# Token sides of 264 and 256 columns in place of two halves of 260

## The chip, the cores and the metric

The kernel runs on one core of a Trainium2 chip. The metric is the device time of one execution in microseconds, the median of several runs of the same kernel. TensorE multiplies (its instructions are called PE in the profile, its weight loads PEld), VectorE (DVE) and ScalarE (ACT) work on rows of 128 partitions, GpSimd (POOL) and SyncE (SP) issue DMAs.

## The reference

One decoder layer is applied to 512 prompt tokens and to 8 sample tokens, 520 in all. With D = 2048 and D_FF = 8192:

```python
h = rmsnorm(x, norm_mix_g)
proj = jnp.einsum('btd,de->bte', h, w_in)            # 2048 -> 3072
# RG-LRU branch (causal conv, two gates, a scan) and a pooling branch -> y_mix
x = x + jnp.einsum('bte,ed->btd', y_mix, w_out)      # 2048 -> 2048
h2 = rmsnorm(x, norm_mlp_g)
f = jax.nn.relu(jnp.einsum('btd,df->btf', h2, w_up)) # 2048 -> 8192
x = x + jnp.einsum('btf,fd->btd', f * f, w_down)     # 8192 -> 2048
```

After it stands a last rmsnorm. The outputs are the 520 rows and the new states of the two branches. The MLP (w_up and w_down) is most of the work.

## The kernel before, in words

All matrices are float32, and each operand is split into a high part rounded for TensorE's fast float32 form (F32R) and a low part, the rest. A product is three matmuls: high x high, low tokens x high weights, high tokens x low weights. ScalarE makes the high parts (a copy), VectorE the low parts (a subtraction). A matmul takes a weight tile of 128 x 128 and streams token columns past it; tokens are the columns.

The 520 tokens are split into two halves of HALF = 260: tokens 0 to 259, and 260 to 511 with the 8 samples behind them. Each half has its own PSUM bank.

The run has these stages. (1) The prompt is loaded and turned, and w_in is applied in 12 pairs of output tiles. A pair is 8 units (`unit`, lines 686 to 705) of 24 matmuls: two k positions, two output tiles, three kinds, two halves. The converted weights of units stand in a ring of four. The branches are computed beside it. (2) w_out is applied in 8 pairs of 8 units in the same way (`out_unit`, line 831). While a pair runs, VectorE and ScalarE finish the one before it: `x2_add` (line 1713) adds the residual, which GpSimd's queue brings back from DRAM two pairs ahead (`load_x2`, line 596), `x2_blocks` (line 1125) scales into four blocks, `x2_sums` (line 1725) forms three sums, `forms_high` and `forms_low` split all seven. (3) The MLP.

The MLP multiplies 2 x 2 blocks by the scheme of Strassen and Winograd, 7 products in place of 8. The token side of a pair of feature tiles is two feature tiles by two halves, that is four blocks A11, A21, A12, A22, and from them seven forms: A11, A12, A22, S1 = A21 + A22, S2 = S1 - A11, S3 = A11 - A21, S4 = A12 - S2. The weight side has seven forms too, made as it goes by `block_sums`, `weights_high` and `weights_low` into three slots. `product(m, r)` (line 859) is one of the seven: in the up stage 24 matmuls (8 feature pairs, three kinds), in the down stage three for each of the feature pairs that its segment takes. The products go into four PSUM banks; A12 is added to the bank of A11, S4 to that of S1, A22 to that of S3, and S2 has a bank to itself. `up_copies` (ScalarE) and `up_sums` (VectorE) read the banks and add them to four output blocks; in the up stage `f_squares`, `f_scale` and `f_sums` make relu squared, the norm, and the sums of the next stage, which go to DRAM and come back (`send_f`, `load_f`, `window_high`, `window_low`).

The up stage has 32 pairs of 7 x 24 = 168 matmuls, 5376. The down stage has 48 segments that cover 32 feature pairs for each of 8 output pairs, 256 x 21 = 5376 more. Every one of these 10752 matmuls has 260 columns. Ahead of the MLP stand fillers (`WARM`, line 72: 14 matmuls of 512 and 24 of 128 columns) that keep TensorE at work while the last forms are made.

The order is written out by hand: each engine has one program, and the engines wait for each other by semaphores. VectorE's program is a list of turns, one per product; in a turn it makes a weight sum, the low weights of this product (`weights_low`), then the sums of the products before it (`up_sums`), then `f_scale` and `f_sums`. An operation that depends on the one before it on VectorE waits for it (`step` and `settle`). At the start of the MLP the order is `x2_add`, `x2_sums`, `block_sums`, `weights_low(0)`.

Lines that set the columns:

```python
out = ps[:, bank_at, 0:HALF]                                   # 862, product
mm = pe.matmul(out, w[:, k, :], x[:, form, :], ...)            # 897, product
pe.matmul(out, wh, high[:, k, a * HALF:(a + 1) * HALF], ...)   # 698, unit
```

Of the kernel before, what the change touches and what calls it, by code (L numbers as in the profile page):

```python
# [26 lines left out]
F32 = mybir.dt.float32  # L27
F32R = mybir.dt.float32r
# [4 lines left out]
P = 128  # L33
D = 2048
# [16 lines left out]
HALF_COLS = PROMPT // 2  # L51
FF = 8192
# [19 lines left out]
WARM = 14 * (512,) + 24 * (128,)  # L72
# [71 lines left out]
H_HIGH_AT, H_LOW_AT, WORK_AT, Y_HIGH_AT, Y_LOW_AT = (n * KC * TOK * 4 for n in range(5))  # L144
W_AT = 5 * KC * TOK * 4
# [3 lines left out]
FORM_SET = FORMS * HALF * 4  # L149
PAIR_BYTES = 2 * TOK * 4  # L150
STAGE_AT = 6 * 2 * FORM_SET
# [53 lines left out]
def build(nc, x_prompt, x_sample, state_lru_h, state_conv, state_pool, norm_mix_g, w_in, conv_w, conv_b,  # L205
# [3 lines left out]
    with ExitStack() as ctx:  # L209
# [30 lines left out]

        x2 = [at_byte(f"x2_{b}", STAGE_AT + b * PAIR_BYTES, [P, 2, TOK]) for b in range(2)]
        blocks = at_byte("blocks", STAGE_AT + 2 * PAIR_BYTES, [P, 4, HALF])
        sums = at_byte("sums", AUX_AT + 2 * UNIT * 4, [P, 3, HALF])

        sets = [at_byte(f"forms{o}", o * 2 * FORM_SET, [P, 2, FORMS, HALF], F32R) for o in range(6)]
        late_high, late_low = (at_byte(f"forms67_{part}", at, [P, 2, FORMS, HALF], F32R)
# [13 lines left out]
        parts = at_byte("product_parts", STAGE_AT + 2 * PAIR_BYTES, [P, 4, HALF])  # L260
        p1_copy, p5_copy, p57, u2 = (parts[:, n] for n in range(4))
        f_out = [at_byte(f"f_out{b}", STAGE_AT + b * PAIR_BYTES, [P, 4, HALF]) for b in range(2)]


        even_sums = at_byte("even_sums", AUX_AT + KP * P * 4, [P, 3, HALF])
        odd_sums = at_byte("odd_sums", Y_HIGH_AT + FREE_Y + 2 * ROWS_BYTES, [P, 2, HALF])
        odd_sum = at_byte("odd_sum", Y_LOW_AT + FREE_Y + 2 * ROWS_BYTES, [P, HALF])
        end_sums = at_byte("end_sums", STAGE_AT, [P, 3, HALF])
# [3 lines left out]
        f_forms = [at_byte(f"f_forms{b}", at, [P, 2, FORMS, HALF], F32R) for b, at in ((0, Y_HIGH_AT + FREE_Y), (1, W_AT))]  # L272
        f_forms += sets[1:] + [at_byte("f_forms7", Y_HIGH_AT, [P, 2, FORMS, HALF], F32R)]
# [8 lines left out]
        part_out = [at_byte(f"part_out{b}", Y_LOW_AT + D_ROWS + b * PAIR_BYTES, [P, 4, HALF]) for b in range(2)]  # L282
        f_in1 = at_byte("f_in1", STAGE_AT, [P, FORMS, HALF])
        x3_at = [slot_at[1] + D_SLOT] + [at + b * PAIR_BYTES for at in (Y_HIGH_AT + FREE_Y, W_AT) for b in range(3)] + [STAGE_AT]
        x3 = {n: at_byte(f"x3_{n}", at, [P, 2, TOK]) for n, at in zip(FINALS, x3_at)}
        y_rows = at_byte("y_rows", 2 * FORM_SET, [P, 16, PROMPT])
        rstd = sb("rstd", [P, TOK])
        scratch = sb("scratch", [P, 4, TOK])
        ident = sb("ident", [P, P])
        ones = sb("ones", [P, P])  # L290
# [5 lines left out]
        xs_rows = sb("xs_rows", [P, P])  # L296
# [33 lines left out]
        samples_y, samples_out = xs_rows, xs_t  # L330
        x_t_dram = nc.dram_tensor("x_t_spill", (KC, P, PROMPT), F32).ap()
        sums_dram = nc.dram_tensor("sums_spill", (OUT_PAIRS, P, 4, HALF), F32).ap()
        f_dram = nc.dram_tensor("f_spill", (DOWN_KP, P, FORMS, HALF), F32).ap()
        f_in = [scratch[:].rearrange("p k (a t) -> p (k a) t", a=2)[:, 0:FORMS, :], f_in1[:]]
# [33 lines left out]
        s_hi, s_lo = sem("s_hi"), sem("s_lo")  # L368
# [52 lines left out]
        def slot_of(q):  # L421
            if q < UP_Q:
                return u_high[q % SLOTS][:], u_low[q % SLOTS][:]
            first, end = SEGMENTS[(q - UP_Q) // PRODUCTS][1:]
            return d_high[q % SLOTS][:, 0:end - first, :], d_low[q % SLOTS][:, 0:end - first, :]

# [138 lines left out]
        def _(pool):  # L565
# [119 lines left out]
        def _(pe):  # L685
            def unit(n, j, buf, high, low):
# [4 lines left out]
                for kk in range(2):  # L691
                    k = 2 * j + kk
                    first, last = k == 0, k == KC - 1
                    for t in range(2):
                        wh, wl = (w[:, s, kk, t * P:(t + 1) * P] for w in (w_high, w_low))
                        for a in range(2):
                            out = ps[:, 4 * buf + 2 * t + a, 0:HALF]
                            pe.matmul(out, wh, high[:, k, a * HALF:(a + 1) * HALF], start=first, stop=False)  # L698
                        for a in range(2):
                            out = ps[:, 4 * buf + 2 * t + a, 0:HALF]  # L700
                            pe.matmul(out, wh, low[:, k, a * HALF:(a + 1) * HALF], start=False, stop=False)  # L701
                        for a in range(2):
                            out = ps[:, 4 * buf + 2 * t + a, 0:HALF]
                            mm = pe.matmul(out, wl, high[:, k, a * HALF:(a + 1) * HALF], start=False, stop=last)  # L704
# [67 lines left out]
            for j in range(PAIR_UNITS):  # L772
# [3 lines left out]
                if j == PAIR_UNITS - 1:  # L776
# [4 lines left out]
                    pe.matmul(ps[:, 7, 0:256], ones[:], rstd[:, 0:256], start=True, stop=True)  # L781
                    pe.matmul(ps[:, 7, 256:512], ones[:], rstd[:, 256:512], start=True, stop=True)
                    pe.matmul(ps[:, 4, 504:512], ones[:], rstd[:, 512:520], start=True, stop=True).then_inc(total_ready, 1)
# [47 lines left out]
            def out_unit(o, j, buf):  # L831
                unit(IN_PAIRS + o, j, buf, y_high, y_low)
# [1239 lines left out]
```

## Time and profile before

| | |
|---|---|
| median of 3 runs | 1841.91 us (1840.62 to 1842.90) |
| the profiled execution: span | 1841.4 us; the page gives no other time of it, and the median of the runs lies 0.5 us above this span |
| TensorE busy | 1812.1 us (98%), 15016 matmuls |
| VectorE busy | 1478.1 us (80%) |
| ScalarE busy | 924.6 us (50%) |
| DMA | 288 MB, 157 GB/s in the mean |

The span is the time from the first to the last instruction. A busy time counts an engine as at work while at least one of its instructions runs; matmuls overlap, so the cost of one is read from how many start in a stretch, not from the length of one (283 ns). In the rows "128x260" is partitions by elements, "x8" a count, "[0.64 <-DVE ...]" idle time of the engine before the instruction and who ended it.

### The profile page before, as it was taken

Reading aid. Unit: us, or ns where it says so; the run is one execution under the profiler, and the core shown is the slowest. Engines: PE = TensorE matmul, PEld = TensorE weight load, DVE = VectorE, ACT = ScalarE, POOL = GpSimd, SP = SyncE. Lnnn points to the kernel's source line nnn. Section 1 sums busy time; section 2 is a strip of 40 time slices with the busy share of each in tenths; the row PEclk is TensorE's granted clock in tenths of the full one; section 3 lists DMA queues with packets and bytes.
Section 4 is the critical chain, followed back from the end, with each engine's and each line's share of the span. In section 5 each row is a group of like instructions: output and inputs, shape, how many; then the busy total and the mean of one; then the engine's idle time right before and its main releaser. Section 6 shows DMA issues by size and latency. Waiting matters only on the chain. (4 is left out here: it accounts for less than half of the span.)

```text
span 1841.4 us, 38079 instructions
## 1 busy us (share of the span) xinstructions
PE 1812.1 (98%) x15016; PEld 1805.0 (98%) x15016; DVE 1478.1 (80%) x2039; ACT 924.6 (50%) x1322; POOL 132.9 (7%) x224
## 2 busy tenths in 40 slices
PE   7999999999999999999999999899999999999998
PEld 7999999999999999999999999899999999999998
DVE  7777785545488888888888888899888888889897
ACT  6555533333344454454445445555555555556565
POOL 3000000200000000000000000110000000001100
PEclk9999999999999999999999999999999999999999
DMA  8333333344354444544444452788666776767742
GB/s 275 103 92 91 97 98 93 116 152 139 99 171 148 160 146 163 173 135 156 148 161 146 143 173 90 213 233 238 185 179 179 199 181 181 192 168 206 230 114 93
DMA packets 209979, 288.19 MB, mean 157 GB/s; under 512 B 9437, under 2 KB 186089, under 8 KB 209808
## 3 DMA queue, kind: packets, MB, share of 16 engines
q1 hardware_dynamic: 185552, 186.75, 33.0%
q0 software_dynamic: 23984, 99.19, 18.7%
q8 instruction: 107, 1.75, 0.4%
q14 instruction: 48, 0.39, 0.1%
q10 hardware_dynamic: 288, 0.11, 0.0%
HBM read 222.00 MB, written 64.53 MB: 156 GB/s over the span
## 5 line engine op out<-in xcount | busy, mean ns | idle before, releaser
L897 PE MATMUL ps<-forms,u_high 128*128 128x260 f32 x2688 | 490.4, 282 | 0.7 <-DVE product_parts L1833 0.7
L897 PEld LDWEIGHTS ps<-forms,u_high 128*128 128x128 f32 x2688 | 413.0, 188 | 0.9 <-issue 0.9
L897 PE MATMUL ps<-forms,u_low 128*128 128x260 f32 x1344 | 374.8, 282 | 0.6 <-DVE u_low L1823 0.6
L897 PE MATMUL ps<-forms,d_high 128*128 128x260 f32 x2240 | 373.6, 283 | 1.0 <-DVE product_parts L1833 1.0
L897 PEld LDWEIGHTS ps<-forms,d_high 128*128 128x128 f32 x2240 | 314.4, 188 | 1.2 <-ACT d_high L1180 1.1
L897 PE MATMUL ps<-f_forms,d_high 128*128 128x260 f32 x1344 | 265.4, 283 | 4.2 <-ACT d_high L1180 1.6
L897 PEld LDWEIGHTS ps<-forms,u_low 128*128 128x128 f32 x1344 | 250.7, 188 | 0.8 <-DVE u_low L1823 0.8
L1363 DVE TENSOR_TENSOR w_low<-raw,w_high 128x512 fp32r<-128x512 f32 x160 | 109.0, 689 | 137.0 <-ACT w_high L992 135.8
L897 PEld LDWEIGHTS ps<-f_forms,d_high 128*128 128x128 f32 x1344 | 204.9, 188 | 6.7 <-ACT d_high L1180 3.7
L897 PE MATMUL ps<-forms,d_low 128*128 128x260 f32 x1120 | 192.5, 283 | 0.0
L992 ACT ACTIVATE w_high<-raw 128x512 fp32r<-128x512 f32 x160 | 99.4, 628 | 180.7 <-PE ps L704 174.6
L698 PE MATMUL ps<-h_high,w_high 128*128 128x260 f32 x768 | 156.2, 285 | 2.8 <-DVE h_low L1588 1.7
L897 PEld LDWEIGHTS ps<-forms,d_low 128*128 128x128 f32 x1120 | 158.7, 188 | 0.0
L1823 DVE TENSOR_TENSOR d_low<-d_odd,d_high 128x768 fp32r<-128x768 f32 (+4 forms) x144 | 124.5, 865 | 40.1 <-ACT d_high L1180 38.9
L1180 ACT ACTIVATE d_high<-d_odd 128x768 fp32r<-128x768 f32 (+4 forms) x144 | 111.2, 772 | 89.1 <-PE ps L897 85.3
L1180 ACT ACTIVATE u_high<-odd_rows 128x1024 fp32r<-128x1024 f32 x96 | 101.3, 1055 | 107.7 <-PE ps L897 107.4
L701 PE MATMUL ps<-h_low,w_high 128*128 128x260 f32 x768 | 155.3, 284 | 0.0
L704 PE MATMUL ps<-h_high,w_low 128*128 128x260 f32 x768 | 155.0, 283 | 0.0
L1823 DVE TENSOR_TENSOR u_low<-odd_rows,u_high 128x1024 fp32r<-128x1024 f32 x96 | 117.6, 1225 | 45.8 <-ACT u_high L1180 45.8
L897 PE MATMUL ps<-f_forms,d_low 128*128 128x260 f32 x672 | 134.4, 283 | 3.0 <-DVE d_low L1823 3.0
L897 PE MATMUL ps<-forms_high,u_high 128*128 128x260 f32 x448 | 125.9, 283 | 0.0
L897 PE MATMUL ps<-forms_high,u_low 128*128 128x260 f32 x448 | 125.7, 283 | 0.0
(305 smaller groups left out, 3578.5 us busy)
## 6 DMA issues: line engine op xcount, KB each, us to landing
even_rows<-in_w_up_dram SPq DMA_DIRECT2D x32, 1024.0 KB, 5.6
odd_rows<-in_w_up_dram SPq DMA_DIRECT2D x32, 1024.0 KB, 5.8
d_even<-in_w_down_dram SPq DMA_DIRECT2D x33, 768.0 KB, 7.1
d_odd<-in_w_down_dram SPq DMA_DIRECT2D x33, 768.0 KB, 5.2
raw<-in_w_in_dram SPq DMA_DIRECT2D x96, 256.0 KB, 2.7
sums_spill<-part_out POOLq DMA_DIRECT2D x40, 520.0 KB, 5.4
scratch<-f_spill POOLq DMA_DIRECT2D x20, 910.0 KB, 7.1
f_spill<-f_out POOLq DMA_DIRECT2D x32, 520.0 KB, 4.7
```

What stands on the lines that cost most here:

```text
L698: pe.matmul(out, wh, high[:, k, a * HALF:(a + 1) * HALF], start=first, stop=False)
L701: pe.matmul(out, wh, low[:, k, a * HALF:(a + 1) * HALF], start=False, stop=False)
L704: mm = pe.matmul(out, wl, high[:, k, a * HALF:(a + 1) * HALF], start=False, stop=last)
L897: mm = pe.matmul(out, w[:, k, :], x[:, form, :], start=(PRODUCT_OPENS[r] and at == 0), stop=at == len(steps) - 1, skip_group_check=True)
L992: act.activation(w_high[:, j % RING].rearrange("p k e -> p (k e)"), raw[:, j % RING, :], ACT.Copy).then_inc(hi_ready, 1)
L1180: act.activation(slot_of(q)[0], weights_of(q), ACT.Copy).then_inc(u_hi, 1)
L1363: dve.tensor_tensor(w_low[:, s].rearrange("p k e -> p (k e)"), raw[:, s, :], w_high[:, s].rearrange("p k e -> p (k e)").bitcast(F32), ALU. ...
L1823: dve.tensor_tensor(low, weights_of(q), high.bitcast(F32), ALU.subtract).then_inc(u_lo, 1)
```

## The change

The two token sides become 256 prompts each with the 8 samples behind them: SIDE = 264 columns, of which the last 8 are the samples. The sample columns belong to the second side; in the first side's forms they are set so that the sums come out right without a product of their own. So the products of A11, S1, S3 and A22 have 264 columns, those of A12, S4 and S2 only 256. The tail of the bank of S2, which nobody writes any more, is cleared once for each of the two buffers (`clear_tail`). w_out is read in cuts of 256 and 264 columns. w_in keeps its halves of 260.

Arrays get the new width, and places move: forms now start at multiples of 32 bytes (1056 bytes apart in place of 1040), the ring of converted weights of w_in and w_out starts 64 bytes later, the weight slots of the MLP move too. The matrix of ones is one column read 128 times. `by_lines` can read columns in another order, but its table `SWEEPS` is empty, so all columns are read in plain order.

```diff
+SIDE = HALF_COLS + SAMPLES
+WIDE = 2 * SIDE
-WARM = 14 * (512,) + 24 * (128,)
+WARM = 28 * (256,) + 24 * (128,)
+PRODUCT_COLS = (SIDE, SIDE, HALF_COLS, SIDE, HALF_COLS, HALF_COLS, SIDE)
+SWEEPS = {}
-H_HIGH_AT, H_LOW_AT, WORK_AT, Y_HIGH_AT, Y_LOW_AT = (n * KC * TOK * 4 for n in range(5))
-W_AT = 5 * KC * TOK * 4
+ARRAY, FORM_SET, PAIR_BYTES = KC * TOK * 4, FORMS * SIDE * 4, 2 * WIDE * 4
+STAGE_AT = 6 * 2 * FORM_SET
+H_HIGH_AT, H_LOW_AT, WORK_AT = (n * ARRAY for n in range(3))
+Y_HIGH_AT = STAGE_AT + 2 * PAIR_BYTES + 4 * SIDE * 4
+Y_LOW_AT = Y_HIGH_AT + ARRAY
+W_AT = Y_LOW_AT + ARRAY + 64
...
-        sets = [at_byte(f"forms{o}", o * 2 * FORM_SET, [P, 2, FORMS, HALF], F32R) for o in range(6)]
+        sets = [at_byte(f"forms{o}", o * 2 * FORM_SET, [P, 2, FORMS, SIDE], F32R) for o in range(6)]
-        ones = sb("ones", [P, P])
+        ones = sb("ones", [P, 1])
+        all_ones = ones[:].broadcast_to([P, P])
...
-                pool.dma_start(x_t_dram[k], scratch[:, k % 4, 0:PROMPT]).then_inc(spilled[k % 4], 16)
+                pool.dma_start(x_t_dram[k // 2, :, 2 * (k % 2):2 * (k % 2) + 2, :],
+                               scratch[:, k % 4, 0:PROMPT].rearrange("p (a t) -> p a t", a=2)).then_inc(spilled[k % 4], 16)
...
             def load_x2(o):
-                pool.dma_start(x2[o % 2][:, :, 0:PROMPT],
-                               x_t_dram[2 * o:2 * o + 2].rearrange("k p t -> p k t")).then_inc(x_back[o % 2], 16)
+                pool.dma_start(x2[o % 2][:].rearrange("p k (a t) -> p (k a) t", a=2)[:, :, 0:HALF_COLS],
+                               x_t_dram[o]).then_inc(x_back[o % 2], 16)
...
+            def by_lines(columns):
+                sweeps = SWEEPS.get(columns.shape[-1])
+                return columns.rearrange("p (m n e) -> p n m e", n=sweeps, e=4) if sweeps else columns
...
             def out_unit(o, j, buf):
-                unit(IN_PAIRS + o, j, buf, y_high, y_low)
+                unit(IN_PAIRS + o, j, buf, y_high, y_low, (0, HALF_COLS, TOK))
...
             def product(m, r):
-                out = ps[:, bank_at, 0:HALF]
+                out = by_lines(ps[:, bank_at, 0:PRODUCT_COLS[r]])
...
+                if m == 1 and r == 5:
+                    pe.wait_ge(tails_clear, 2)
...
-                    mm = pe.matmul(out, w[:, k, :], x[:, form, :], start=(PRODUCT_OPENS[r] and at == 0), stop=at == len(steps) - 1,
+                    mm = pe.matmul(out, w[:, k, :], by_lines(x[:, form, 0:PRODUCT_COLS[r]]), start=(PRODUCT_OPENS[r] and at == 0), stop=at == len(steps) - 1,
...
             pe.wait_ge(s_hi, 2)
+            pe.wait_ge(tails_clear, 1)
             for n in WARM:
-                x = s_high[0][:, S3:S3 + (2 if n > HALF else 1), 0:min(n, PROMPT // 2)]
+                x = s_high[0][:, S3, 0:n]
...
             def x2_add(o):
-                step(dve.tensor_copy(x[:, :, PROMPT:TOK],
-                                     xs_t[:].rearrange("p (b c) -> p c b", b=SAMPLES)[:, 2 * o:2 * o + 2, :]))
+                step(dve.tensor_copy(v[:, :, :, HALF_COLS:SIDE],
+                                     of_samples.unsqueeze(2).broadcast_to([P, 2, 2, SAMPLES])))
...
-                dve.tensor_tensor(v, ps[:, 4 * (o % 2):4 * (o % 2) + 4, 0:HALF].rearrange("p (k a) t -> p k a t", a=2), v,
-                                  ALU.add).then_inc(pair_evac, 1)
+                dve.tensor_tensor(v[:, :, 0, 0:HALF_COLS], sides[:, :, 0, 0:HALF_COLS], v[:, :, 0, 0:HALF_COLS], ALU.add)
+                dve.tensor_tensor(v[:, :, 1, :], sides[:, :, 1, 0:SIDE], v[:, :, 1, :], ALU.add).then_inc(pair_evac, 1)
...
             # x2_sums and f_sums, alike
-                step(dve.tensor_tensor(a21, a11, a21, ALU.subtract))
+                step(dve.tensor_tensor(a21[:, 0:HALF_COLS], a11[:, 0:HALF_COLS], a21[:, 0:HALF_COLS], ALU.subtract))
+                step(dve.tensor_copy(a21[:, HALF_COLS:SIDE], a22[:, HALF_COLS:SIDE]))
                 settle()
+                step(dve.tensor_copy(a11[:, HALF_COLS:SIDE], s1[:, HALF_COLS:SIDE]))
                 dve.tensor_tensor(s4, a12, s2, ALU.subtract).then_inc(sums_ready, 1)
...
+            def clear_tail(o):
+                dve.wait_ge(pair_evac, o + 5)
+                dve.memset(ps[:, 4 * (o % 2) + BANK_D, HALF_COLS:SIDE], 0.0).then_inc(tails_clear, 1)
...
                     elif j == 7:
                         squares_add(n - 1)
+                        if n == OUT_PAIRS - 1:
+                            clear_tail(n - 1)
...
             squares_add(OUT_PAIRS - 1)
+            clear_tail(OUT_PAIRS - 1)
```

All other lines of the diff put SIDE for HALF and WIDE for TOK in the arrays of the MLP and of the last norm.

## Rows read from the trace of the kernel before

**Rows 1.** The page: busy us, share of the span and instructions of each engine.
```profile
PE 1812.1 (98%) x15016; PEld 1805.0 (98%) x15016; DVE 1478.1 (80%) x2039; ACT 924.6 (50%) x1322; POOL 132.9 (7%) x224
```
**Rows 2.** TensorE by stretches: length, busy us (matmuls), granted clock, DMA share, GB/s.
```profile
60.00:300.00 240.00, 240.00 (x2016) 1.00 0.31 94
340.00:500.00 160.00, 159.03 (x1336) 1.00 0.41 132
560.00:1170.00 610.00, 609.85 (x5085) 1.00 0.45 150
1255.00:1770.00 515.00, 515.00 (x4294) 1.00 0.70 189
```
**Rows 3.** TensorE's waits, 520 to 1170 us: who for whom, total, times, longest.
```profile
PE ps L897 <- DVE product_parts L1833: 0.7, 1, 0.7
PE ps L897 <- ACT product_parts L1208: 0.2, 1, 0.2
```
**Rows 4.** TensorE's waits, 1170 to 1260 us.
```profile
PE ps L897 <- DVE d_low L1823: 3.0, 4, 1.5
...
PE ps L897 <- ACT product_parts L1208: 0.5, 2, 0.4
```
**Rows 5.** The fillers of line 905 by stretches: also weight loads ahead of the clock.
```profile
510.62:513.86 3.24, 3.24 (x14) 2.64 (x15) 1.00 0.52 145
513.92:516.49 2.57, 2.57 (x25) 2.57 (x23) 1.00 0.89 237
```
**Rows 6.** TensorE in a stretch of w_in, columns as in rows 2.
```profile
47.20:49.00 1.80, 1.80 (x10) 0.50 0.47 139
```
**Rows 7.** The timeline of TensorE there: start us, length us, instruction.
```profile
48.01 0.64 PE L704 MATMUL ps<-h_high,w_low 128*128 128x260 f32 x2
48.44 0.64 PE L698 MATMUL ps<-h_high,w_high 128*128 128x260 f32 x2
```
**Rows 8.** Two neighbouring units of w_out, TensorE, columns as in rows 2.
```profile
407.78:410.61 2.83, 2.83 (x26) 1.00 0.34 94
410.61:413.49 2.88, 2.88 (x26) 1.00 0.30 91
```
**Rows 9.** The timeline of TensorE: the start of a unit and of its seventh matmul.
```profile
407.78 0.40 PE L698 MATMUL ps<-y_high,w_high 128*128 128x260 f32 x2
...
408.48 0.40 PE L698 MATMUL ps<-y_high,w_high 128*128 128x260 f32 x2
```
**Rows 10.** VectorE, 340 to 530 us, by line: count, busy us, mean ns, idle before.
```profile
L1722 DVE TENSOR_TENSOR x<-ps,x 128x1040 f32<-128x1040 f32 x8 | 9.9, 1241 | 9.1 <-PE ps L704 8.8
...
L1733 DVE TENSOR_TENSOR sums<-blocks 128x260 f32<-128x260 f32 x8 | 3.4, 423 | 1.4 <-ACT blocks L1130 1.4
...
L1717 DVE COPY x<-xs_t 128x16 f32<-128x16 f32 x8 | 1.3, 167 | 0.0
...
L1753 DVE MEMSET sel<- 128x1 f32 x1 | 0.1, 59 | 0.0
```
**Rows 11.** One up pair, busy us by engine: PE, PEld, DVE, ACT, POOL.
```profile
721.64:741.78 20.15, 20.15 (x170) 20.15 (x169) 17.14 (x21) 9.95 (x12) 1.61 (x3) 1.00 0.59 195
```
**Rows 12.** The hand-over, columns as in rows 11.
```profile
1170.00:1260.00 90.00, 82.91 (x661) 80.03 (x661) 81.42 (x129) 51.07 (x88) 10.97 (x16) 1.00 0.83 236
```
**Rows 13.** The timeline from the last w_out matmul to the first low weights.
```profile
510.89 1.24 DVE L1722 TENSOR_TENSOR x<-ps,x 128x1040 f32<-128x1040 f32 x1 [8.84 <-PE ps L704]
...
514.01 0.43 DVE L1735 TENSOR_TENSOR sums<-sums,blocks 128x260 f32<-128x260 f32 x1
514.36 0.42 DVE L1736 TENSOR_TENSOR blocks<-blocks 128x260 f32<-128x260 f32 x1
...
516.30 1.22 DVE L1823 TENSOR_TENSOR u_low<-even_rows,u_high 128x1024 fp32r<-128x1024 f32 x1
...
517.57 0.39 PE L897 MATMUL ps<-forms,u_low 128*128 128x260 f32 x1 [0.64 <-DVE u_low L1823]
```
**Rows 14.** DMA issues by line: count, KB each, median us to landing.
```profile
x<-x_t_spill POOLq DMA_DIRECT2D x8, 512.0 KB, 4.5
```

More of the change, by code:

```diff
@@ L237, in build @@
         pool_last = at_byte("pool_last", LAST_AT + (4 + 2 * SAMPLES) * HEADS * 4, [P, POOL_BUF + SAMPLES, HEADS])
-        x2 = [at_byte(f"x2_{b}", STAGE_AT + b * PAIR_BYTES, [P, 2, TOK]) for b in range(2)]
-        blocks = at_byte("blocks", STAGE_AT + 2 * PAIR_BYTES, [P, 4, HALF])
-        sums = at_byte("sums", AUX_AT + 2 * UNIT * 4, [P, 3, HALF])
-        sets = [at_byte(f"forms{o}", o * 2 * FORM_SET, [P, 2, FORMS, HALF], F32R) for o in range(6)]
-        late_high, late_low = (at_byte(f"forms67_{part}", at, [P, 2, FORMS, HALF], F32R)
+        x2 = [at_byte(f"x2_{b}", STAGE_AT + b * PAIR_BYTES, [P, 2, WIDE]) for b in range(2)]
+        blocks = at_byte("blocks", STAGE_AT + 2 * PAIR_BYTES, [P, 4, SIDE])
+        sums = at_byte("sums", AUX_AT + 2 * UNIT * 4, [P, 3, SIDE])
+        sets = [at_byte(f"forms{o}", o * 2 * FORM_SET, [P, 2, FORMS, SIDE], F32R) for o in range(6)]
+        late_high, late_low = (at_byte(f"forms67_{part}", at, [P, 2, FORMS, SIDE], F32R)
                                for part, at in (("high", Y_HIGH_AT), ("low", Y_LOW_AT)))
@@ L696, in unit @@
                         for a in range(2):
-                            out = ps[:, 4 * buf + 2 * t + a, 0:HALF]
-                            pe.matmul(out, wh, high[:, k, a * HALF:(a + 1) * HALF], start=first, stop=False)
+                            out, at = ps[:, 4 * buf + 2 * t + a, 0:cuts[a + 1] - cuts[a]], slice(cuts[a], cuts[a + 1])
+                            pe.matmul(by_lines(out), wh, by_lines(high[:, k, at]), start=first, stop=False)
                         for a in range(2):
-                            out = ps[:, 4 * buf + 2 * t + a, 0:HALF]
-                            pe.matmul(out, wh, low[:, k, a * HALF:(a + 1) * HALF], start=False, stop=False)
+                            out, at = ps[:, 4 * buf + 2 * t + a, 0:cuts[a + 1] - cuts[a]], slice(cuts[a], cuts[a + 1])
+                            pe.matmul(by_lines(out), wh, by_lines(low[:, k, at]), start=False, stop=False)
                         for a in range(2):
-                            out = ps[:, 4 * buf + 2 * t + a, 0:HALF]
-                            mm = pe.matmul(out, wl, high[:, k, a * HALF:(a + 1) * HALF], start=False, stop=last)
+                            out, at = ps[:, 4 * buf + 2 * t + a, 0:cuts[a + 1] - cuts[a]], slice(cuts[a], cuts[a + 1])
+                            mm = pe.matmul(by_lines(out), wl, by_lines(high[:, k, at]), start=False, stop=last)
                 mm.then_inc(unit_used, 1)
@@ L930, in totals @@
                     for a in range(2):
-                        mm = pe.matmul(ps[:, 0, col + t:col + t + 1], scratch[:, tiles + a, t * P:(t + 1) * P], ones[:, 0:1],
+                        mm = pe.matmul(ps[:, 0, col + t:col + t + 1], wide[:, tiles + a, token_tile(t)], ones[:, 0:1],
                                        start=(a == 0), stop=(a == 1))
@@ L2024, in _ @@
             by_sample = [sample_squares[:, n, :].rearrange("p (b c) -> p b c", b=SAMPLES) for n in range(3)]
-            a, b = (scratch[:, 2 + t, PROMPT:TOK].unsqueeze(2).broadcast_to([P, SAMPLES, KC]) for t in range(2))
-            tails = [x3[LAST_N][:, t, PROMPT:TOK].unsqueeze(2).broadcast_to([P, SAMPLES, KC]) for t in range(2)]
+            a, b = (wide[:, 2 + t, WIDE - SAMPLES:WIDE].unsqueeze(2).broadcast_to([P, SAMPLES, KC]) for t in range(2))
+            tails = [x3[LAST_N][:, t, WIDE - SAMPLES:WIDE].unsqueeze(2).broadcast_to([P, SAMPLES, KC]) for t in range(2)]
             dve.tensor_tensor(by_sample[0], a, b, ALU.add).then_inc(samples_sq, 1)
```

125 lines of the change are left out of this document (65 added, 60 removed).

## The prediction

> **What bounds the kernel now.** First the busy times: TensorE is busy for 1812.1 of 1841.4 us, VectorE for 1478.1 and ScalarE for 924.6 [rows 1]. TensorE is the bound if its busy time is work and not waiting, so the table by stretches comes next [rows 2]. In the two stretches of the MLP (560 to 1170 us: the up products; 1255 to 1770 us: the down products) it is busy for 1124.85 of 1125 us, at the full granted clock, with 5085 and 4294 matmuls: one starts every 610/5085 = 119.96 ns and 515/4294 = 119.94 ns. The waits say the same from the other side: in 650 us (520 to 1170) TensorE waits 0.9 us in all [rows 3]. Longer waits stand in one place only, where the up products hand over to the down products: 6.9 us between 1170 and 1260, five kinds behind VectorE and ScalarE of which the longest and the shortest are shown [rows 4]. So the time is the number of MLP matmuls, 10752 (32 x 7 x 24 up, as many down), times what one costs, and the change alters the columns of each of them.
>
> What does a column cost? All MLP matmuls have 260 columns, but the filler ahead of the MLP has others: 14 matmuls of 512 columns fill 3.24 us, 231.4 ns each [rows 5]. Between 260 and 512 columns lie 111.5 ns: **0.4425 ns a column and 4.9 ns a matmul** (119.95 - 260 x 0.4425). This is 6% over the 0.4167 ns of a column at 2.4 GHz. In a short stretch where the granted clock is 0.50 the surplus is gone: pairs of 260 columns start 0.43 us apart [rows 6, 7], 216 ns each, which is 260 columns at 1.2 GHz. Something supplies columns a little slower than 2.4 GHz takes them, and it is paid by the column.
>
> It is not paid quite evenly. In the w_out stage the same 24 matmuls of 260 columns take 2.83 us for one k position and 2.88 us for the next, in every pair of tiles again [rows 8] (the stretches run from the first start of a unit to that of the next; the two counted over 24 still run from the unit ahead). That is 117.9 against 120.0 ns; the first six starts of a cheap unit are even 0.70 us, 116.7 ns each [rows 9]. Only the place in memory differs, so addresses are worth about 2 ns.
>
> **The change part by part.** Columns of the MLP: of seven products four have 264 columns and three 256, 1824 in place of 1820. 10752/7 = 1536 sets of seven times 4 columns are 6144 columns, at 0.4425 ns **+2.72 us**. The single prices by the line are 118.2 ns for 256 and 121.7 ns for 264. Neither width stands in the trace. For 256 the bounds are 115.7 ns (the 512-column row is two rows of 256: 231.4/2 [rows 5]) and 120.0 (no cheaper than 260 [rows 2]); for 264 they are 120.0 (no dearer) and 123.8 (the 2.1 ns between cheap and dear units on top of 121.7). I take the line, since both its points are rows and 256 lies 4 columns from one of them.
>
> The Trainium skill ("TensorE: Matmul & The Clock Gate", Back-to-back issue gap) gives N/2.4 + 2.5 ns for a warm matmul. By it 260 columns would take 110.8 ns, which the 119.95 ns here contradict; the 6144 columns would then come to 2.56 us.
>
> w_out: 1536 matmuls of 260 become 768 of 256 and 768 of 264, by the line 0. With both prices at their bounds it is 768 x (115.7 + 120.0 - 239.9) = -3.2 us to 768 x (120.0 + 123.8 - 239.9) = +3.0 us.
>
> Filler: 28 of 256 for 14 of 512, 28 x 118.2 = 3.31 us for 3.24. It ends earlier than the first product can start (that waits 0.6 us for its low weights, below), so 0.
>
> VectorE per up pair: f_sums gets two copies of 8 columns, each at most as long as the copy of 16 columns, 0.167 us [rows 10]. Token-wide operations grow by 4 columns in 260; 423 ns at 260 and 1241 ns at 1040 elements [rows 10] give 1.05 ns an element, and a pair has 52 more elements (f_scale 16, the four evacuating sums 20, f_sums 16), 0.055 us. Together 0.39 us, beside 20.15 us of TensorE in which VectorE works 17.14 [rows 11]: 3.0 us of idle time cover it. It stands ahead of the low weights of the next turn in VectorE's queue, and TensorE waits for those; without the cover it would cost 32 x 0.39 = 12.5 us. In the down products the copies are absent and a pair grows by 20 elements, 0.02 us.
>
> Hand-over, 1170 to 1260: VectorE works 81.4 of 90 us [rows 12] and TensorE does wait here [rows 4]. Some 22 us of this are token-wide; 1.5% of that is 0.34 us, and I count 0.2 as paid (0 to 0.4).
>
> Start of the MLP: the chain from the last w_out matmul to the first low weights runs through the addition (1.24 us), the copies to blocks, four sums, one weight sum, and the low weights, which TensorE awaits for 0.64 us [rows 13]. On this chain the addition falls into two (0.07 us: 150 ns of start per operation, from the two points above, less the 0.08 us by which neighbours overlap, 514.01 + 0.43 against 514.36), and two tail copies come in (2 x 0.09, as 0.167 less the same overlap): **+0.3 us** (0 to 0.5). The clearing of the PSUM tails ("clear_tail") adds a wait of TensorE ahead of the filler; it is queued on VectorE behind the sum of squares, eight units of 2.85 us long have begun by then, and a memset is 0.06 us [rows 10], so it is long done. The second clearing is awaited by product 5 of pair 1, 20 us later.
>
> DMAs: the pieces of x come back as 1 KB instead of 2 KB pieces. A load lands 4.5 us after its issue [rows 14] and is issued about two tiles (2 x 22.8 us) ahead, so even twice that is covered. Spills grow by 1.5%. The last chain is transposes and row totals of unchanged size; its token-wide steps grow by 4 ns each, **+0.05 us**.
>
> Sum: 2.72 + 0 + 0.2 + 0.3 + 0.05 = +3.3 us on a span of 1841.4. The median of the runs, 1841.91, lies 0.5 us above that span, so I forecast 1845.2 us, +0.18%.
>
> **The rivals.** *Whole groups of eight columns (faster).* If columns are supplied in eights, 260 already pays for 264, and 256 saves a whole group: 8 x 0.4425 = 3.54 ns. Then 1536 x 3 and 768 matmuls save it, -19.0 us, and with 0.55 us of the side costs the time is 1823.4. For it: 119.95 ns lies above 231.4/2 by more than the 1.8 ns of four columns. Against: 260 columns also went at 116.7 ns [rows 9], below the line, which leaves little that is rounded up.
>
> *Addresses (either sign).* All offsets of the token sides become multiples of 32 bytes where they were multiples of 16, and the weight slots and the ring of w_in and w_out move by 64 bytes. If this shifts the mean by 0.6 ns, a little over a quarter of the 2.1 ns between units [rows 8], over the 14592 matmuls of w_in, w_out and the MLP, it is 8.8 us: 1836.4 or 1854.0. It turns the sign of my forecast from -0.23 ns a matmul on. For it are the repeating differences of [rows 8]; against a large value, that all offsets occur in each layout and the w_in, w_out, up and down stretches, laid out differently, average 119.0, 119.8 (its one wait of 1.0 us included), 119.96 and 119.94 ns [rows 2].
>
> The Trainium skill (the same page, Part 2, Step-by-step) says that loading the next tile's weights takes no read bandwidth from the running matmul, since they have ports of their own. By that rule placement of weights against tokens would cost nothing and this rival would go; the 2.83 and 2.88 us of [rows 8] show that something about place is paid, so I keep it.
>
> *256 no cheaper than 260 (slower).* Weights are loaded for every matmul; the 128-column fillers start 2.57/23 = 112 ns apart, not 61.5 as by the line [rows 5], so a second limit exists. If it holds short matmuls at 120 ns, only the growth is left: (1536 x 4 + 768) x 1.77 ns = +12.2 us, 1854.7. Against: 112 ns is under 118.2.
>
> *VectorE uncovered (slower):* +12.5 us, 1857; the idle 3.0 us per pair speak against it.
>
> **How the numbers follow.** Line with small costs: 0.52, own range 1842 to 1849. Addresses cheaper 0.13, addresses dearer 0.13, groups of eight 0.10, no cheaper 256 or uncovered VectorE 0.12. The range 1830 to 1855 leaves out the groups of eight and some ends. About 0.2%, 3.7 us, is what a measurement here can tell from no change. My forecast lies just under that bound: of the line's 0.52 I give 0.22 to slower and 0.30 to no change; addresses cheaper splits 0.08 faster and 0.05 no change, the dearer cases (0.25) are slower, the groups faster. Faster 0.18, same 0.35, slower 0.47.
>
> **What would show it.** The stretch of the up products: seven products of 24 matmuls at 121.7 ns (2.92 us) and 118.2 ns (2.84 us), a pair 20.19 us. Products of 256 at 115.7 to 116.5 ns beside 264 at 120 would show the groups; all at 120 or over, the floor; differences among products of one width, the addresses. New waits of TensorE for VectorE between 560 and 1170 would show the cover gone. I am wrong if the mean over the MLP leaves 119.7 to 120.6 ns.

## The result, and the profile after

The changed kernel takes **1848.49 us** in the median of 5 runs (1847.04 to 1849.35), the kernel before 1841.44 in 5 runs beside it (1839.64 to 1842.90). The ratio is 1.0032 with a 95% interval of 1.0017 to 1.0047, which is +5.9 us (3.1 to 8.7); the two medians themselves lie 7.05 us apart. The kernel is slower: the interval leaves out no change, and its middle lies above the 0.2% that can be told from no change.

The page of after begins like that of before [rows 1]. Columns are busy time, share of the span, instructions.

```profile
PE 1815.8 (98%) x15030; PEld 1809.4 (98%) x15030; DVE 1488.2 (81%) x2129; ACT 927.2 (50%) x1322; POOL 133.4 (7%) x224
```

TensorE's busy time grew by 3.7 us and VectorE's by 10.1, with 90 more instructions. To see where TensorE's time went, cut the span where a stage starts its first matmul, in each trace: w_in, w_out with the filler behind it, up pair 0, up pairs 1 to 31, the down products. The columns are start and end, length, busy time (matmuls), granted clock, DMA share, GB/s. First the kernel before:

```profile
12.51:322.73 310.22, 307.63 (x2537) 0.99 0.37 115
322.73:516.49 193.76, 192.57 (x1605) 1.00 0.41 131
516.49:540.36 23.87, 22.52 (x178) 1.00 0.54 178
540.36:1164.82 624.46, 624.46 (x5211) 1.00 0.45 149
1164.82:1824.30 659.48, 651.28 (x5394) 1.00 0.68 185
```

And the kernel after, the same stages:

```profile
11.78:320.44 308.66, 304.98 (x2538) 1.00 0.38 117
320.44:515.44 195.00, 193.82 (x1618) 1.00 0.41 130
515.44:539.72 24.28, 22.53 (x178) 1.00 0.54 176
539.72:1166.01 626.29, 626.29 (x5211) 1.00 0.45 150
1166.01:1827.90 661.89, 654.49 (x5393) 1.00 0.69 185
```

Line by line the differences are +1.24 us for w_out, +0.41 for the first up pair, +1.83 for the other 31 and +2.41 for the down products; the tail (17.15 and 17.13 us) is unchanged. Together **+5.9 us**, which is the middle of the interval above. The first line has the other sign, -1.56 us, and w_in starts 0.73 us earlier. That part is not the change's. Over all the kernels traced here it starts between 11.35 and 12.51 us, and where w_in is read as in before, it lasts between 308.3 and 310.6 us. So the two spans, 1841.4 and 1845.0, differ by only 3.6 us. A span of one execution holds a front that varies by 2 to 3 us; the stages behind it repeat to a few tenths (the down products, in four kernels here whose MLP matmuls are those of the change, take 661.9 to 662.4 us).

Nor is the growth a matter of waits. TensorE waits as long in the up stage as before [rows 3]. These are its waits in the kernel after, from 520 to 1160 us (who for whom, total, times, longest):

```profile
PE ps L917 <- DVE product_parts L1865: 0.9, 1, 0.9
```

At the hand-over (1160 to 1260 us) the names have changed places against [rows 4], and the sum is 6.4 us where it was 6.9:

```profile
PE ps L917 <- DVE d_low L1855: 2.1, 3, 1.5
PE ps L917 <- DVE product_parts L1865: 2.0, 3, 0.9
PE ps L917 <- ACT product_parts L1234: 1.5, 1, 1.5
...
```

What has grown is the price of a matmul. The seven products of up pair 10 in the kernel after, one line each, in the columns of the stages above. Where the stretch goes from the first start to the next product's first start, the count holds 24 matmuls and two that still run from ahead.

```profile
721.54:724.45 2.91, 2.91 (x26) 1.00 0.99 348
724.45:727.37 2.92, 2.92 (x26) 1.00 0.25 102
727.37:730.21 2.84, 2.84 (x26) 1.00 0.58 157
730.21:733.13 2.92, 2.92 (x26) 1.00 0.61 210
733.13:735.98 2.85, 2.85 (x26) 1.00 0.00 0
735.98:738.82 2.84, 2.84 (x26) 1.00 0.65 176
738.82:741.76 2.94, 2.94 (x26) 1.00 1.10 402
```

The third, fifth and sixth have 256 columns and take 2.84 to 2.85 us; the others have 264 and take 2.91 to 2.94. The DMA share goes from 0.00 to 1.10 meanwhile, and the price does not follow it.

The chain from the last w_out matmul to the first low weights, in the kernel after (start us, length us, instruction, idle time before; against [rows 13]):

```profile
509.82 0.69 DVE L1745 TENSOR_TENSOR x<-ps,x 128x512 f32<-128x512 f32 x1 [8.71 <-PE ps L722]
510.42 0.70 DVE L1746 TENSOR_TENSOR x<-ps,x 128x528 f32<-128x528 f32 x1
...
513.71 0.16 DVE L1760 COPY blocks<-blocks 128x8 f32<-128x8 f32 x1
513.91 0.17 DVE L1762 COPY blocks<-sums 128x8 f32<-128x8 f32 x1
...
515.47 1.22 DVE L1855 TENSOR_TENSOR u_low<-even_rows,u_high 128x1024 fp32r<-128x1024 f32 x1
...
516.74 0.39 PE L917 MATMUL ps<-forms,u_low 128*128 128x264 f32 x1 [0.84 <-DVE u_low L1855]
```

From the start of the addition to the end of the low weights it is 6.87 us (509.82 to 516.69) where it was 6.63 (510.89 to 517.52); the wait is 0.84 where it was 0.64.

Left to explain are 0.35 to 0.42 ns per MLP matmul and 0.8 ns per w_out matmul. In what follows the price of a matmul is the mean distance from its start to the next one's start in the trace, over the up pairs 1 to 31, the down products or w_out, those with a wait in them left out: 119.90, 119.91 and 119.07 ns before; 120.25, 120.33 and 119.86 after.

### The profile page after: what moved, and what is told of

The parts are those of the page before. It is cut to its first block and busy times, and to the rows that moved or that the text cites. A ratio compares the mean times of both kernels' runs of the same rounds, so it can differ in the third digit from the quotient of the medians.

```text
span 1845.0 us, 38198 instructions
## 1 busy us (share of the span) xinstructions
PE 1815.8 (98%) x15030; PEld 1809.4 (98%) x15030; DVE 1488.2 (81%) x2129; ACT 927.2 (50%) x1322; POOL 133.4 (7%) x224
## 5 line engine op out<-in xcount | busy, mean ns | idle before, releaser
L917 PE MATMUL ps<-forms,u_high 128*128 128x264 f32 (+1 forms) x2688 | 491.9, 283 | 0.9 <-DVE product_parts L1865 0.9
L917 PE MATMUL ps<-forms,u_low 128*128 128x264 f32 (+1 forms) x1344 | 375.2, 283 | 0.8 <-DVE u_low L1855 0.8
L917 PE MATMUL ps<-forms,d_high 128*128 128x256 f32 (+1 forms) x2240 | 374.6, 283 | 1.0 <-DVE product_parts L1865 1.0
L917 PE MATMUL ps<-f_forms,d_high 128*128 128x264 f32 (+1 forms) x1344 | 267.0, 285 | 4.3 <-DVE product_parts L1865 2.0
L1384 DVE TENSOR_TENSOR w_low<-raw,w_high 128x512 fp32r<-128x512 f32 x160 | 108.9, 689 | 136.9 <-ACT w_high L1013 135.8
L917 PE MATMUL ps<-forms,d_low 128*128 128x256 f32 (+1 forms) x1120 | 192.9, 283 | 0.0
L917 PE MATMUL ps<-f_forms,d_low 128*128 128x264 f32 (+1 forms) x672 | 135.2, 284 | 2.1 <-DVE d_low L1855 2.1
L917 PE MATMUL ps<-forms_low,u_high 128*128 128x264 f32 (+1 forms) x448 | 126.0, 284 | 0.0
L917 PE MATMUL ps<-forms_high,u_high 128*128 128x264 f32 (+1 forms) x448 | 125.9, 283 | 0.0
```

Source lines behind the costliest of these rows:

```text
L917: mm = pe.matmul(out, w[:, k, :], by_lines(x[:, form, 0:PRODUCT_COLS[r]]), start=(PRODUCT_OPENS[r] and at == 0), stop=at == len(steps) - 1 ...
L1384: dve.tensor_tensor(w_low[:, s].rearrange("p k e -> p (k e)"), raw[:, s, :], w_high[:, s].rearrange("p k e -> p (k e)").bitcast(F32), ALU. ...
```

## The experiments

Each but the last two of the section was run once; the last two were run several times beside the kernel before. The time of a single run says little here, since all runs of the kernel before lie between 1839.64 and 1844.60 us. One stretch per kernel carries most verdicts: the number of matmuls in 580 us of the up stage (560 to 1140 us), less the two that run over from ahead, gives the price. In the kernel after it is 580 us / 4823 = 120.26 ns:

```profile
560.00:1140.00 580.00, 580.00 (x4825) 1.00 0.45 150
```

**One width for all seven products, in the places of the change.** My theory was that a column costs 0.4425 ns; the rivals were groups of eight columns, a floor at 260, and the places of the arrays.

```diff
-PRODUCT_COLS = (SIDE, SIDE, HALF_COLS, SIDE, HALF_COLS, HALF_COLS, SIDE)
+PRODUCT_COLS = 7 * (HALF_COLS,)   # 256; in the others 7 * (HALF,), 260, and 7 * (SIDE,), 264
...
```

The lines that are not shown clear more of the PSUM tails and let TensorE wait for that earlier.

> The changed kernel with all seven MLP products at 256 columns (the sample columns of four products are left out, their PSUM tails are cleared instead; all places in memory as changed). Line theory (0.4425 ns a column, 4.9 ns a matmul, plus what the changed kernel's places cost): all 10752 MLP matmuls at 118.2 to 118.6 ns, 4 x 1536 x 8 columns less = -21.7 us against the changed kernel. Groups of eight columns: 256 columns at 115.7 to 116.5 ns, -40 us. A floor for short matmuls: 120 ns, 0 to -3 us.

> The changed kernel with all seven MLP products at 260 columns (four sample columns of four products are left out, PSUM tails cleared; places as changed). This is the width of before in the places of after. Line theory with unchanged place costs: 119.9 ns as before the change, -2.7 us against the changed kernel. Places dearer: above 119.9 by what the places cost, 120.1 to 120.2 by the changed kernel's mean of 120.29 less 0.25 for the columns. Groups of eight: as dear as 264 columns, 121.7 ns.

> The changed kernel with all seven MLP products at 264 columns (the samples' part of three products is computed too many, so the sample rows come out otherwise; places as changed). Line theory: 121.7 to 122.1 ns, 3 x 1536 x 8 columns more = +16.3 us against the changed kernel, and the step from 256 to 264 is 3.5 ns, from 256 to 260 half of that. Groups of eight: the step from 260 to 264 is 0.

The same stretch in the kernels with 256, with 260 and with 264 columns:

```profile
560.00:1140.00 580.00, 580.00 (x4906) 1.00 0.46 152
```

```profile
560.00:1140.00 580.00, 580.00 (x4833) 1.00 0.45 150
```

```profile
560.00:1140.00 580.00, 580.00 (x4777) 1.00 0.46 151
```

| columns N | time us | up ns | down ns | mean | over N/2.4 ns |
|---|---|---|---|---|---|
| 256 | 1831.76 | 118.27 | 118.35 | 118.31 | 11.64 |
| 260 | 1846.27 | 120.07 | 120.03 | 120.05 | 11.72 |
| 264 | 1859.51 | 121.48 | 121.82 | 121.65 | 11.65 |

The steps are 1.74 and 1.60 ns for four columns. So groups of eight, where 260 and 264 would cost the same, are refuted, and so is a floor, where 256 and 260 would. In the mean of the two stages a column costs (121.65 - 118.31)/8 = 0.417 ns, which is 1/2.4 ns, and what stands over it is 11.6 to 11.7 ns at each width. So over these eight columns the surplus over full speed looks **paid by the matmul**, not by the column. That is not shown: the prediction's 0.4425 ns would add only 0.2 ns over eight columns, and the two stages by themselves give 0.401 and 0.434 ns a column.

The surplus is not the same for all matmuls either. The filler has 28 matmuls of 256 columns in the kernel after (columns as in [rows 5]):

```profile
509.54:512.81 3.27, 3.26 (x28) 3.27 (x29) 1.00 0.52 131
```

That is 116.8 ns each, 10.1 over N/2.4, where the 14 of 512 columns before, two rows of 256, cost 231.4 ns, 18.1 over it [rows 5].

The times follow the prices in the up stage only. With 256 columns the up pairs 1 to 31 take 10.3 us less than in the change, and the down products 5.0 less where their prices alone would give 10.6. With 264 columns it is 6.4 more, and 5.2 more where the prices give 8.0. At the hand-over (1130 to 1350 us) TensorE's waits are 8.8 us with 256 columns, 6.4 in the change and 4.8 with 264: the cheaper the matmuls, the longer TensorE waits there for the other engines. So these two miss the -21.7 and +16.3 us of the expectations: their times are 16.7 us under that of the change and 11.0 above it.

The middle line shows something else. It has the 260 columns of the kernel before in every MLP matmul, and costs 120.05 ns instead of 119.90. Of what its matmuls read, only the places are different, and they cost 0.17 ns in the up and 0.12 in the down products: 5208 x 0.17 + 5376 x 0.12 = **1.5 us**.

The Trainium skill ("TensorE: Matmul & The Clock Gate", Back-to-back issue gap) has the same form, N/2.4 and a constant, for a matmul by itself, and says that in a stream of weight loads and matmuls both set the spacing. The slope agrees with this case in the mean; the constant here, where each matmul loads its weights, is 11.7 ns and not the 2.5 stated there for one by itself.

**w_out in halves of 260 again.** The cut goes back; the addition takes the columns as they then fall, so four of them land at the wrong side. The rest of the change stays.

```diff
-                unit(IN_PAIRS + o, j, buf, y_high, y_low, (0, HALF_COLS, TOK))
+                unit(IN_PAIRS + o, j, buf, y_high, y_low)
...
```

> The changed kernel with w_out read in 260 and 260 columns again, from the places of after (four token columns land at the wrong side, so rows near the cut come out otherwise). If the 256/264 split itself made the w_out stage dearer (119.85 ns a matmul in place of 119.14): back to 119.1, and w_out 1.1 us shorter. If the places did it (weights 64 bytes later): it stays at 119.8. By the rotation seen in w_in, where the unit costs 117.92, 119.92, 119.46, 118.83 only moved on by one unit, I expect 119.1 with the same four values rotated.

TensorE from 340 to 500 us, first in the kernel after, then with halves of 260:

```profile
340.00:500.00 160.00, 159.03 (x1328) 1.00 0.41 130
```

```profile
340.00:500.00 160.00, 159.03 (x1336) 1.00 0.41 130
```

Eight more matmuls in the same busy time: 159.03/1334 = 119.21 ns against 159.03/1326 = 119.93, and the kernel before has the same 1336 [rows 2]. Without the one interval in each that is over 220 ns the prices are 119.15 and 119.86 ns. The run took 1846.80 us. So nearly all of w_out's loss comes with the unequal widths; 1536 x 0.71 = 1.1 us come back without them, and the 0.08 ns that are left against before (119.07) are 0.1 us.

**The wide half of w_out first.** Is it the order, or the place of the second half? In the change the second half starts at column 256; here it starts at 264.

```diff
-                unit(IN_PAIRS + o, j, buf, y_high, y_low, (0, HALF_COLS, TOK))
+                unit(IN_PAIRS + o, j, buf, y_high, y_low, (0, SIDE, TOK))
...
```

> The changed kernel with w_out's two reads the other way round: the first 264 columns at the start of a token row, the last 256 from 1056 bytes on (eight token columns land at the wrong side, so rows near the cut come out otherwise). The widths are the same, only the second read's place is 32 bytes off a multiple of 256 beside the first's, where the changed kernel has both at the same place (0 and 1024 bytes). If the split of the widths makes w_out dearer: 119.85 ns a matmul again. If the places do: it goes back towards 119.2, w_out about 1 us shorter.

It took 1847.77 us, and w_out stays dear: 120.02 ns. By halves, in the order read:

| w_out | first half | second half |
|---|---|---|
| 260, 260 (halves of 260) | 118.75 | 119.54 |
| 256, 264 (the change) | 117.61 | 122.11 |
| 264, 256 | 121.04 | 118.99 |

Move the first row by 0.417 ns a column. The first halves should then be 117.1 and 120.4, and lie 0.5 and 0.6 above that; the second halves should be 121.2 and 117.9, and lie 0.9 and 1.1 above. So both halves pay in either order, the second more. Whether a matmul pays for following one of another width, or the second for where it starts, these runs don't tell apart: the start at 260 columns was tried with equal widths only. **This stays open**; what is shown is that the unequal cut costs 0.7 to 0.9 ns a matmul whichever half is the wide one.

**The tail copies left out.** A test of VectorE's cover: the two copies of 8 columns in `x2_sums` and `f_sums` go.

```diff
-                step(dve.tensor_copy(a21[:, HALF_COLS:SIDE], a22[:, HALF_COLS:SIDE]))
...
-                step(dve.tensor_copy(a11[:, HALF_COLS:SIDE], s1[:, HALF_COLS:SIDE]))
```

> The changed kernel without the two tail copies in x2_sums and in f_sums (so the sample columns of the sums, and the sample rows, come out otherwise). If VectorE's idle time covers them: the up products keep 120.25 ns a matmul and take the same time within 0.2 us, VectorE is 0.2 to 0.4 us less busy per pair, and only the start of the MLP (the first up pair took 24.28 us after, 23.87 before) gets 0.1 to 0.2 us back. If they are paid in the up stage: up to 32 x 0.3 = 10 us back.

VectorE from 560 to 1140 us, in the kernel after and without the copies:

```profile
560.00:1140.00 580.00, 497.57 (x630) 1.00 0.45 150
```

```profile
560.00:1140.00 580.00, 493.14 (x572) 1.00 0.46 151
```

VectorE is rid of 58 copies and 4.4 us, 0.15 us a pair. TensorE's up pairs 1 to 31 take 626.28 us in both and its matmuls 120.25 ns in both. The cover holds; only the first pair, which waits for VectorE, gains 0.14 us (24.28 to 24.14). The run took 1848.21 us.

**Another order of columns.** If the place of an array is worth tenths of a nanosecond, the order in which its columns are read could be worth more. `by_lines` reads the columns in runs of four, 16 bytes, and in several sweeps: with three, a sweep takes every third run. It permutes what goes in and what comes out alike, in the MLP and in w_out, so nothing else changes. w_in with its 260 columns keeps the plain order.

```diff
-SWEEPS = {}
+SWEEPS = {264: 2, 256: 2}   # in the others {264: 3, 256: 4}, {264: 11, 256: 8} and {264: 33, 256: 32}
```

> The changed kernel, with columns of the 264 and 256 wide matmuls read in two sweeps: every second run of 4 columns (16 bytes) first, then the others; the PSUM side in the same order, so the results are the same. If the 11.7 ns of surplus per matmul come from neighbouring 16-byte runs read one after another (in themselves or against the weights being loaded), the MLP matmul falls below 118, by up to 9 ns: down to -97 us. If they are a cost per matmul whatever the order: 120.3 ns as it is, 0. If broken runs cost extra: over 120.3.

> As sweeps2, with 3 sweeps (264 columns, runs of 4 columns 48 bytes apart) and 4 sweeps (256 columns, 64 bytes apart). If the price rises with the distance between runs (sweeps2, 32 bytes: 119.9 ns; 176 and 128 bytes: 123.5; over 500 bytes: 129.8): between 119.9 and 123 ns. If only distances of 128 bytes and more are dear: 119.9 again or less.

> As sweeps2, with 11 sweeps (264) and 8 sweeps (256): runs of 4 columns 176 and 128 bytes apart. Order theory: depends on the distance, so 264 and 256 part further than the 3.4 ns of their columns; fixed cost: 121.7 and 118.3 ns; broken runs dear: a rise as in sweeps2.

> As sweeps2, but with 33 sweeps (264 columns) and 32 (256 columns): two runs of 4 columns half a row apart, then the next two. Order theory: another mean than sweeps2, below 118; fixed cost per matmul: 120.3 ns; broken runs dear: about the same rise as sweeps2, since every run of 4 columns is broken off in both.

The up stage of the kernels with 2 sweeps, with 3 and 4, with 11 and 8, with 33 and 32:

```profile
560.00:1140.00 580.00, 580.00 (x4836) 1.00 0.46 152
```

```profile
560.00:1140.00 580.00, 580.00 (x4940) 1.00 0.46 151
```

```profile
560.00:1140.00 580.00, 580.00 (x4701) 1.00 0.45 150
```

```profile
560.00:1140.00 580.00, 580.00 (x4474) 1.00 0.43 142
```

| sweeps of 264, of 256 | time us | up ns | down ns | w_out ns |
|---|---|---|---|---|
| plain order (the change) | 1848.49 (median) | 120.25 | 120.33 | 119.86 |
| 2, 2 | 1845.63 | 119.97 | 119.86 | 119.73 |
| 3, 4 | 1818.66 | 117.45 | 117.60 | 116.89 |
| 11, 8 | 1883.05 | 123.43 | 123.52 | 122.15 |
| 33, 32 | 1957.97 | 129.71 | 129.95 | 129.5 |

The order alone moves a matmul between 117.5 and 129.8 ns, at the same columns, weights and places. Calling the distance from one run to the next a step: 32 bytes gain little, 48 and 64 bytes gain 2.8 ns, the longer steps of 128 bytes and over lose. The expectations for two sweeps, under 118 ns or 120.3 and more, both missed the 119.9 measured. In the version with 3 and 4 sweeps, 256 columns cost 114.9 to 115.5 ns and 264 columns 118.7 to 119.5.

That version took 1818.66 us in its one run, where the kernel before took 1841.58: some 23 us faster than before and 30 faster than the change. As it stands it was not run again. Its stages repeat in the last experiment, which holds it whole: w_out 190.47 us in both traces, up pairs 1 to 31 611.70 and 611.69, down products 651.31 and 651.65.

**The two small gains together.** w_out in equal halves of 260, the columns then sorted into the sides of 256 and 264 by the addition, and 2 sweeps in the MLP.

```diff
-SWEEPS = {}
+SWEEPS = {264: 2, 256: 2}
...
-                unit(IN_PAIRS + o, j, buf, y_high, y_low, (0, HALF_COLS, TOK))
+                unit(IN_PAIRS + o, j, buf, y_high, y_low)
...
-                dve.tensor_tensor(v[:, :, 1, :], sides[:, :, 1, 0:SIDE], v[:, :, 1, :], ALU.add).then_inc(pair_evac, 1)
+                dve.tensor_tensor(v[:, :, 1, 0:4], sides[:, :, 0, HALF_COLS:HALF], v[:, :, 1, 0:4], ALU.add)
+                dve.tensor_tensor(v[:, :, 1, 4:SIDE], sides[:, :, 1, 0:HALF], v[:, :, 1, 4:SIDE], ALU.add).then_inc(pair_evac, 1)
```

> Results as the reference: w_out is multiplied in 260 and 260 columns again, and x2_add sorts the columns to their sides with one more operation; MLP as changed, but read in two sweeps as in sweeps2. If the costs add up: -1.0 us in w_out and -4.3 us in the MLP against the changed kernel, that is some 0.5 us above before (between 0.9990 and 1.0015 of it). If the places of before in the MLP are not to be had back, it does not get under before.

Median 1843.71 us of 11 runs (1841.99 to 1847.54) against 1841.58 of 15; the ratio is 1.0014, interval 1.0005 to 1.0023. That lies inside the range expected, but above the 0.5 us over before that stood in its middle. Its stretches of w_out and of the up stage:

```profile
340.00:500.00 160.00, 159.03 (x1336) 1.00 0.41 130
560.00:1140.00 580.00, 580.00 (x4837) 1.00 0.45 150
```

w_out is back at 119.11 ns and the MLP at 119.97 and 119.86, about the prices of before (119.07, 119.90, 119.91). So the 5.9 us come down to 2.6 (0.9 to 4.2) when these two are answered; added up by stages, as above, the rest is 1.3 us, of which 0.5 are the first up pair.

**3 and 4 sweeps, and 5 for the 260 columns of w_in.** 260 columns are 65 runs of four, so only 5 or 13 sweeps come out even.

```diff
-SWEEPS = {}
+SWEEPS = {264: 3, 256: 4, 260: 5}
```

> Results as the reference: as sweeps3_4, and the 260-column matmuls of w_in read in 5 sweeps (65 runs of 4 columns allow 5 or 13 only), 80 bytes apart. Outside w_in as sweeps3_4: MLP 117.5 ns, w_out 116.9 ns a matmul, -23 us against before. w_in costs 119.44 ns in plain order; if the price of an order goes by the distance between runs (48 and 64 bytes cheap, 128 dear), 80 bytes lie between: 117 to 121 ns, w_in -6 to +4 us. At 117 ns the widths of the change would not have been needed for the gain of the order, since 260 columns could have been read so. Total 1812 to 1823 us, 0.984 to 0.990 of before.

Median 1854.85 us (1853.9 to 1855.6) against 1842.04 of 9 runs, ratio 1.0069, interval 1.0055 to 1.0083, where 0.984 to 0.990 was expected. The miss is all in w_in. TensorE from 60 to 300 us with 3 and 4 sweeps (w_in plain), then with 5 in w_in:

```profile
60.00:300.00 240.00, 240.00 (x2015) 1.00 0.32 95
```

```profile
60.00:300.00 240.00, 240.00 (x1771) 1.00 0.28 83
```

TensorE is busy all the time at the full granted clock in both, and waits for nothing. In the second a w_in matmul costs 136.9 ns against 119.2 in the first (some 120 of the 1771 are matmuls of the branches, which stay in plain order and at 120 ns). w_in takes 345.60 us in place of 310.24, 35.4 us more, and that turns a version 23 us faster into one 12.8 us slower. So a broken order can cost far more than the plain one. Whether the width or the step of 80 bytes does it is open: five sweeps were run at 260 columns only, 13 sweeps not at all.

## Why the prediction came out as it did

It forecast slower by 3.3 us, and slower it is, by 5.9. Step by step:

- **What bounds the kernel: right.** The time moved with the price of a matmul and little else; TensorE's waits in the MLP stayed within 0.5 us.
- **Columns of the MLP, +2.72 us: right in size, its reason not borne out.** The 6144 columns cost 6144 x 0.417 = 2.56 us, and the single prices 118.2 and 121.7 ns were measured as 118.3 and 121.65. Read without any slope, from 260 columns in the places of the change to the change itself, the prices grow by 0.18 ns up and 0.30 down, 2.5 us. The step said that the surplus "is paid by the column", from a line through 260 and 512 columns. From 256 to 264 it is 11.6 to 11.7 ns a matmul in the mean, with no growth, though the runs can't tell the 0.2 ns that the line asks for. And the line's far point was a matmul of another kind: two rows of 256 in the filler, where even one row of 256 costs 116.8 ns and not 118.2. A slope across two kinds of matmul mixes the column's price with other costs.
- **Places, a rival of "either sign": real, per matmul a quarter of the size I gave it, and missing from the sum.** I priced it at 0.6 ns over 14592 matmuls, 8.8 us. The 260-column experiment measures 0.12 to 0.17 ns in the MLP, 1.5 us, and nothing in w_in in the mean (119.23 and 119.20 ns). The sum had it at 0.
- **w_out, 0: failed.** It costs 119.86 ns in place of 119.07, 1536 x 0.79 = 1.2 us, inside the bounds of -3.2 to +3.0. The step added the prices of 256 and 264 as if the two did not meet; cut so and read in turn, they cost 0.7 to 0.9 ns more than equal halves.
- **VectorE per up pair, 0.39 us, covered: right.** VectorE works 17.41 us in pair 10, 0.27 more than before [rows 11], and without the copies TensorE is no faster.
- **Hand-over, +0.2:** the waits fell by 0.5 us, but the matmuls around them started that much less densely: what the MLP stages grew beyond the price of their matmuls, 4.24 - 2.56 - 1.5, is 0.2 us. That this meets the forecast is partly luck. It is no more than the same stage differs by between traces, and the hand-over gives back part of what the matmuls lose: the down products take 14.9 us more than their matmuls at their price before and 15.1 in the change, but 16.8 in the kernel with 260 columns and 15.6 in the two with 2 sweeps, where a matmul costs nearly what it did before.
- **Start of the MLP, +0.3:** the chain grew by 0.24 us, the first pair by 0.41, of which 168 x 0.35 ns, 0.06, are columns and places. The clearing of the tails shows up in no wait.
- **Groups of eight, floor at 260, VectorE uncovered: refuted** by the table of three widths and by the copies left out.
- **The offset to the median.** I put the median 0.5 us above the span of before. In all five runs of after the time lies 2.0 to 2.2 us above the span, and in 26 other runs of the kernel before it lies 1.8 to 1.9 above, so the execution profiled before was about 1843.3 us, above its five runs (its w_in stage was among the longest). A change forecast on one span is not hurt by this, but the comparison of the two spans is: 3.6 us in place of 5.9.

Summed up, each by the price of a matmul: columns 2.56, places 1.5, w_out 1.24 with the filler, hand-over 0.2, first pair 0.41, tail 0: 5.9 us. The sum in the prediction lacked the second and the third term, both of which rest on where and in which turn columns are read, and not on how many there are.

## What to carry to other kernels

When all matmuls of a stage change width, price them from two rows of the same kind of matmul, and keep the constant apart from the slope; and don't take the mean price of two widths for the price of the two in alternation. Where a stage is nothing but back-to-back matmuls at full clock, the order in which columns are read is a knob of its own: it was worth 23 us against the kernel before, in one run, four times what the change of widths cost. And to compare two executions, compare stage by stage; a span holds a front that varies by as much as a small change is worth.

## What was not expected of the hardware

- **A matmul of the MLP, with its own weights, costs some 11.7 ns over N/2.4:** 11.64, 11.72 and 11.65 ns at 256, 260 and 264 columns, in the mean of the two stages. In the filler it is 10.1 ns at 256 columns and 18.1 at 512 in two rows.
- **The price depends on where tokens and weights lie to each other.** Four units of w_in in a row, the same four before and after; only the ring of the weights has moved. Against the tokens of w_in it starts 1600 bytes later, 64 more than 6 x 256 (the 64 bytes named ahead of the prediction are its move against the tokens of w_out):

```profile
125.36:128.19 2.83, 2.83 (x26) 1.00 0.40 130
128.19:131.06 2.88, 2.88 (x26) 1.00 0.63 187
131.06:133.93 2.87, 2.87 (x26) 1.00 0.29 86
133.93:136.78 2.85, 2.85 (x26) 1.00 0.32 92
```

```profile
122.96:125.81 2.85, 2.85 (x26) 1.00 0.40 129
125.81:128.64 2.83, 2.83 (x26) 1.00 0.66 187
128.64:131.52 2.88, 2.88 (x26) 1.00 0.33 90
131.52:134.39 2.87, 2.87 (x26) 1.00 0.31 91
```

The pattern 2.83, 2.88, 2.87, 2.85 has moved on by one unit. From one unit to the next the tokens move on by two rows of 2080 bytes, 4160, which is 64 more than a multiple of 256. So 64 bytes in the weights and one unit in the tokens undo each other, as they would if the distance between the two, up to a multiple of 256 bytes, set the price. That is inferred from this one move of the ring. The w_out of the run with halves of 260, where the move is 64 bytes, agrees: its units take 2.85, 2.83, 2.88 and 2.87 us from the first of a pair on, as w_in does after.

The Trainium skill (the same page, Part 2, Step-by-step) says that loading the next weights takes no read bandwidth from the running matmul. By it the place of weights against tokens would not matter; these rows differ by it, by up to 2 ns a matmul.

- **The order of reading is worth up to 12 ns a matmul,** from 117.5 (3 and 4 sweeps of 16-byte runs) to 129.8 (33 and 32) and, for 260 columns in 5 sweeps, 136.9, at the full granted clock throughout. No run here shows why: with the step from one run to the next the price of the up products falls (32 bytes: -0.3 ns; 48, at 264 columns: -2.5; 64, at 256: -3.2) and rises (128, at 256: +4.8; 176, at 264: +2.0; 512, at 256: +10.1; 528, at 264: +9.0), and that of w_in rises (80, at 260: +17.7), but not in step with its length.
